# Eight-core hybrid decoder: the mixers of a tile in another order, scores by row halves, and spare banks in the first tile

### What is the reference?

```python
D_MODEL, SEQ, DEPTH, G, D_FF = 1024, 2048, 2, 256, 2816
for l in range(DEPTH):
    h = rmsnorm(x, norm_mix_pre[l])
    (a_b, a_c, a_u, b_p, c_q, c_f, c_i, c_g, d_a, d_g) = jnp.split(h @ w_in[l], 10, axis=-1)
    ya, buf = causal_dwconv(a_c * a_u, s_conv[:, l], conv_w[l])          # A, width 3
    ya = a_b * ya
    pooled, buf = multiscale_pool(b_p, s_pool[:, l], start_pos)          # B, windows 2, 4, 8, 16
    yb = einsum(pooled, pool_w[l]) * pool_scale[l]
    yc, st = hgrn2(c_q, c_f, c_i, c_g, lower[l], s_hgrn[:, l], hgrn_norm[l])   # C
    u = d_a * jax.nn.sigmoid(d_g)
    yd, buf = causal_dwconv(u, s_conf[:, l], conf_dw[l])                 # D, width 31
    yd = silu(layernorm(yd + conf_b[l], conf_ln_g[l], conf_ln_b[l]))
    x = x + rmsnorm(concatenate([ya, yb, yc, yd]) @ w_out[l], norm_mix_post[l])
    h = rmsnorm(x, norm_ffn_pre[l])
    x = x + rmsnorm((silu(h @ w_gate[l]) * (h @ w_up[l])) @ w_down[l], norm_ffn_post[l])

def hgrn2(zq, zf, zi, zg, lower, s0, norm_g):
    q = silu(zq);  f = lb + (1 - lb) * sigmoid(zf);  logf = log(max(f, F_MIN));  k = 1 - f;  v = zi
    # in chunks: b = cumsum(logf); scores q*exp(b) against k*exp(-b); state carried over
    o, s = hgrn2_scan(q, k, v, logf, s0)
    return headRMSNorm(o) * norm_g * silu(zg), s
```

### What was edited?

The order of the mixer steps is new: pool projections (bp) and the gated convolution (ac, au, ab) first; then the forget gate (cf) with its chain of steps (p1a to p1d, k1, s0) placed between the projections dg, da, cq, the values (v) and the output gate (gg); then the wide convolution (cv) and its norm (zb, ln1 to ln4) between the chunks of the recurrence (ca, cb). Some groups move to other banks. In the first tile alone (`g == 0`) the projections ab and da take the idle feed-forward banks. The score matmuls take both of their banks first and then alternate between rows 0 to 63 and 64 to 127. GpSimd waits for four pieces of x, not eight, ahead of the first weight. The tables of PLACES are new for all three engines.

```diff
--- before.py
+++ after.py
@@ -155,18 +155,15 @@
 def mixer_steps(g):
 
     st = [("sq", g, q) for q in range(4)] + [("stats", g, 1)] + [("h", g, q) for q in range(4)]
-    a = [("ac", g, 0), ("au", g, 0), ("ab", g, 0), ("ac", g, 1), ("ab2", g, 0), ("au", g, 1), ("ab", g, 1), ("bp", g, 0),
-         ("ab2", g, 1), ("pa", g, 0), ("dg", g, 0), ("da", g, 0), ("pb", g, 0), ("bp", g, 1), ("da2", g, 0), ("dg", g, 1),
-         ("da", g, 1), ("pa", g, 1), ("da2", g, 1), ("pb", g, 1)]
-    if g % NTILE == 0:
-        a = a[:2] + [("dw", g)] + a[2:]
-    st += a
-    st += [("bw", g, 0), ("cq", g, 0), ("bw", g, 1), ("cf", g, 0), ("cv", g, 0), ("cq", g, 1), ("cv", g, 1), ("zb", g, 0), ("cf", g, 1)]
-    st += [("p1a", g), ("zb", g, 1), ("ln1", g), ("p1b", g, 0), ("p1b", g, 1), ("ln2", g), ("p1c", g, 0), ("p1c", g, 1), ("ln3", g),
-           ("k1", g), ("p1d", g, 0), ("p1d", g, 1), ("s0", g), ("ln4", g)]
-    st += [("gg", g, 0), ("gg", g, 1), ("v", g, 0), ("v", g, 1), ("v", g, 2)]
-    st += [("ca", g, 0), ("ca", g, 1), ("cb", g, 0), ("ca", g, 2), ("cb", g, 1), ("ca", g, 3), ("cb", g, 2), ("ca", g, 4),
-           ("cb", g, 3), ("cb", g, 4), ("hq", g), ("hn", g), ("hm", g)]
+    dw = [("dw", g)] if g % NTILE == 0 else []
+    st += [("bp", g, 0), ("bp", g, 1), ("ac", g, 0), ("pa", g, 0), ("au", g, 0), ("pb", g, 0), ("ab", g, 0), ("pa", g, 1), ("ac", g, 1),
+           ("ab2", g, 0), ("au", g, 1), ("pb", g, 1), ("ab", g, 1), ("ab2", g, 1)] + dw
+    st += [("bw", g, 0), ("cf", g, 0), ("bw", g, 1), ("cf", g, 1), ("dg", g, 0), ("p1a", g), ("da", g, 0), ("p1b", g, 0), ("dg", g, 1),
+           ("p1b", g, 1), ("da", g, 1), ("cq", g, 0), ("cq", g, 1), ("p1c", g, 0), ("p1c", g, 1), ("k1", g), ("p1d", g, 0), ("p1d", g, 1),
+           ("s0", g), ("v", g, 0), ("v", g, 1), ("v", g, 2), ("gg", g, 0), ("gg", g, 1), ("da2", g, 0), ("da2", g, 1)]
+    st += [("cv", g, 0), ("cv", g, 1), ("ca", g, 0), ("zb", g, 0), ("ca", g, 1), ("zb", g, 1), ("cb", g, 0), ("ca", g, 2), ("cb", g, 1),
+           ("ln1", g), ("ca", g, 3), ("cb", g, 2), ("ln2", g), ("ca", g, 4), ("cb", g, 3), ("ln3", g), ("cb", g, 4), ("ln4", g),
+           ("hq", g), ("hn", g), ("hm", g)]
     st += [("wo", g, m) for m in range(8)] + [("stats", g, 2)] + [("r2", g, k) for k in range(9)]
     st += [("stats", g, 3)] + [("h3", g, q) for q in range(4)]
     return st
@@ -189,38 +186,38 @@
 PLACES = {
     "PE": (
         "",
-        "90000502303021401104230c001000200121111111122062a00000050000",
-        "0d000000000000000005000055b100090c1100004111111112208a000000",
...
         "",
     ),
     "ACT": (
         "",
-        "900000703030205010106030404060100040202020100408040303050000",
-        "00900000000010101010500070e01010804040605020020205000a030302",
...
         "",
     ),
     "DVE": (
         "",
-        "06020602040303010b00020003030b000002020202030000000000000000",
-        "0102020102060000000002030a080a020003030b02020000000000000000",
...
         "",
     ),
 }
@@ -484,6 +481,9 @@
         tallies += [t for b_ in x_in for t in b_] + sh_in + udx_in + wb_out + outs
         mbank, fbank = Banks(PM), Banks(PF)
 
+        def spare(g):
+            return fbank if g == 0 else mbank
+
         def unit(*name):
             return WR[:, slot_of[name], :]
 
@@ -513,7 +513,7 @@
                 pool.dma(copy, WR[:, slot, 0:w]).then_inc(wb_out[n % NWB], ("wb", n))
                 stored[(name[0] // NTILE,) + name[1:]] = n
 
-            for k in range(8):
+            for k in range(4):
                 pool.wait_ge(x_in[0][k], ("x", 0))
             for i, (name, slot) in enumerate(units):
                 unit_key = (name[0] // NTILE,) + name[1:]
@@ -546,8 +546,8 @@
                     mm = two_halves(f, ONEB[:], src[:, k], k, 8)
                 mm.then_inc(pe_done, ("nst", kind, g))
 
-            def proj(g, name, group, bank, reader, key):
-                f = mbank.take(pe, group, bank, 2, reader, key)
+            def proj(g, name, group, bank, reader, key, banks=mbank):
+                f = banks.take(pe, group, bank, 2, reader, key)
                 wait_unit(pe, g, *name)
                 u = unit(g, *name)
                 for k in range(8):
@@ -562,16 +562,16 @@
                 proj(g, ("in", 4 + c), ("Au", g, c), (0, 2)[c], dve_done, ("ua", g, c))
 
             def ab(g, c):
-                proj(g, ("in", 0 + c), ("Ab", g, c), (2, 0)[c], dve_done, ("mixA", g, c))
+                proj(g, ("in", 0 + c), ("Ab", g, c), (2, 0)[c], dve_done, ("mixA", g, c), spare(g))
 
             def bp(g, c):
                 proj(g, ("in", 6 + c), ("Bp", g, c), (2, 0)[c], act_done, ("pb", g, c))
 
             def dg(g, c):
-                proj(g, ("in", 18 + c), ("Dg", g, c), (0, 2)[c], act_done, ("sig", g, c))
+                proj(g, ("in", 18 + c), ("Dg", g, c), (2, 2)[c], act_done, ("sig", g, c))
 
             def da(g, c):
-                proj(g, ("in", 16 + c), ("Da", g, c), (2, 0)[c], dve_done, ("ud", g, c))
+                proj(g, ("in", 16 + c), ("Da", g, c), (2, 0)[c] if g == 0 else 0, dve_done, ("ud", g, c), spare(g))
 
             def bw(g, c):
                 f = mbank.take(pe, ("Bw", g, c), 2, 2, act_done, ("mixB", g, c))
@@ -589,7 +589,7 @@
                 mm.then_inc(pe_done, ("Dc", g, c))
 
             def cq(g, p):
-                proj(g, ("in", 8 + p), ("Cq", g, p), 0, act_done, ("q", g, p))
+                proj(g, ("in", 8 + p), ("Cq", g, p), (2, 0)[p], act_done, ("q", g, p))
 
             def cf(g, p):
                 proj(g, ("in", 10 + p), ("Cf", g, p), 0, act_done, ("f", g, p))
@@ -613,7 +613,7 @@
                 vs = slot_of[(g, "in", 12)]
                 wait_unit(pe, g, "in", 12)
                 wait_unit(pe, g, "in", 13)
-                f = mbank.take(pe, ("V", g, q), q, 1, act_done, ("v", g, q))
+                f = mbank.take(pe, ("V", g, q), (2, 3, 0)[q], 1, act_done, ("v", g, q))
                 for i, ch in enumerate(((0, 1), (2, 3), (4,))[q]):
                     lo, n = (CHUNK[ch], 128) if ch < 4 else (256, 32)
                     for k in range(8):
@@ -630,18 +630,20 @@
                     pe.wait_ge(dve_done, ("KT", g, p))
                     t = pe.transpose(f[0:n, p * 128:(p + 1) * 128], KT[:, p, lo:lo + n], IDB)
                 t.then_inc(pe_done, ("TK", g, ch))
+                f = [mbank.take(pe, ("S", g, ch, h), h, 1, dve_done, ("at", g, ch, h)) for h in range(2)]
+                rows = [slice(h * 64, (h + 1) * 64) for h in range(2)]
+                for p in range(2):
+                    pe.wait_ge(dve_done, ("QT", g, p))
+                    if ch < 4:
+                        for h, r in enumerate(rows):
+                            pe.matmul(f[h][0:64, p * 128:p * 128 + 64], KT[r, p, lo:lo + 64], QT[r, p, lo:lo + 64], True, True)
+                        mm = [pe.matmul(f[h][:, p * 128 + 64:p * 128 + 128], KT[r, p, lo:lo + 128], QT[r, p, lo + 64:lo + 128], True, True)
+                              for h, r in enumerate(rows)]
+                    else:
+                        mm = [pe.matmul(f[h][0:32, p * 128:p * 128 + 32], KT[r, p, lo:lo + 32], QT[r, p, lo:lo + 32], True, True)
+                              for h, r in enumerate(rows)]
                 for h in range(2):
-                    r = slice(h * 64, (h + 1) * 64)
-                    f = mbank.take(pe, ("S", g, ch, h), h, 1, dve_done, ("at", g, ch, h))
-                    for p in range(2):
-                        pe.wait_ge(dve_done, ("QT", g, p))
-                        if ch < 4:
-                            pe.matmul(f[0:64, p * 128:p * 128 + 64], KT[r, p, lo:lo + 64], QT[r, p, lo:lo + 64], True, True)
-                            mm = pe.matmul(f[:, p * 128 + 64:p * 128 + 128], KT[r, p, lo:lo + 128], QT[r, p, lo + 64:lo + 128],
-                                           True, True)
-                        else:
-                            mm = pe.matmul(f[0:32, p * 128:p * 128 + 32], KT[r, p, lo:lo + 32], QT[r, p, lo:lo + 32], True, True)
-                    mm.then_inc(pe_done, ("S", g, ch, h))
+                    mm[h].then_inc(pe_done, ("S", g, ch, h))
 
             def cb(g, ch):
                 e = ch % 2
@@ -984,7 +986,7 @@
                     dve.wait_ge(cpa_out, ("cpa", 0))
                 dve.copy(CARA[:, c, :], UAp[:, c, 512:514]).then_inc(dve_done)
                 dve.copy(STGA[:, c, 4 * t:4 * t + 4], UAs[:, c, :, 8:10]).then_inc(dve_done, ("stga", g, c))
-                f = mbank.of(("Ab", g, c))
+                f = spare(g).of(("Ab", g, c))
                 dve.wait_ge(pe_done, ("Ab", g, c))
                 dve.wait_ge(dve_done, ("accs", g, c, 2))
                 dve.tt(prompt(MIX[:, c]), halves(ACC[:, c]), ps_prompt(f), ALU.mult).then_inc(dve_done)
@@ -1046,7 +1048,7 @@
 
             def da(g, c):
                 t, l = g % NTILE, g // NTILE
-                f = mbank.of(("Da", g, c))
+                f = spare(g).of(("Da", g, c))
                 if t == 0:
```

(30 more changed lines are left out.)

### What does the profiler show before the change?

The page is one execution under the profiler, slowest core; times in us unless marked ns, Lnnn a source line. Parts: engine busy times, 40 slices in busy tenths (PEclk is TensorE's granted clock), DMA queues, the critical chain, the costliest instruction groups (busy, mean ns, idle before and its releaser), DMA issues.

```text
span 1773.1 us, 38032 instructions; the slowest of 8 cores (1762.5 to 1773.1 us)
## 1 busy us (share of the span) xinstructions
PE 1634.5 (92%) x14064; PEld 1307.9 (74%) x14064; DVE 844.2 (48%) x1790; ACT 756.2 (43%) x1182; POOL 516.8 (29%) x966
## 2 busy tenths in 40 slices
PE   4666999999999999999999979999999999999995
PEld 3444877888778787788778756788877888778884
DVE  5455554345533564355552635527464357435312
ACT  2445273533635326443455323644363532744111
POOL 2312433223234222223323333323222422222220
PEclk9867999999999999999999989999999999999998
DMA  9924998776569754349846998857656885434542
GB/s 211 229 60 107 216 203 184 116 215 193 148 150 210 228 158 143 118 150 230 234 116 169 200 247 200 155 117 195 197 158 126 197 277 156 130 120 135 181 130 100
DMA packets 128564, 301.71 MB, mean 170 GB/s; under 512 B 23424, under 2 KB 36864, under 8 KB 128384
## 3 DMA queue, kind: packets, MB, share of 16 engines
q0 software_dynamic: 92192, 246.67, 57.6%
q1 hardware_dynamic: 36192, 52.60, 9.5%
HBM read 282.48 MB, written 70.97 MB: 199 GB/s over the span
## 4 chain that ended last, share of the span: by engine, by line
PE 73%; ACT 6%; DVE 6%; SPq 6%; DMA 5%; issue 4%; DVEq 0%; ACTq 0%; POOL 0%; POOLq 0%
PE pf L94 45%; PE pm L94 27%; SPq L130 6%; ACT L100 3%; DMA XB<-x 2%; DMA WR<-w_in_u 1%; DVE FFR L103 1%; DMA UDX<-FFR 1%; DVE HF L111 1%; DVE NTMP L111 1%; ACT RSTM L100 1%; ACT TMPF L100 1%; DVE MR L114 1%; DVE MR L103 1%; DMA XB<-xT 1%
## 5 line engine op out<-in xcount | busy, mean ns | idle before, releaser
L94 PE MATMUL pf<-HF,WR 128*128 128x272 bf16 x5632 | 682.7, 280 | 18.7 <-ACT TMPF L100 9.8
L94 PEld LDWEIGHTS pf<-HF,WR 128*128 128x128 bf16 x5632 | 546.3, 98 | 132.6 <-issue 30.3
L130 POOL DMA_DIRECT2D WR<-wb x520 | 279.5, 539 | 742.2 <-PE pf L94 450.2
L94 PE MATMUL pf<-ACTB,WR 128*128 128x272 bf16 x2816 | 335.8, 279 | 0.4 <-DMA WR<-w_down_u 0.4
L94 PEld LDWEIGHTS pf<-ACTB,WR 128*128 128x128 bf16 x2816 | 273.2, 98 | 52.3 <-issue 1.8
L94 PE MATMUL pm<-H,WR 128*128 128x272 bf16 x2304 | 287.6, 283 | 23.3 <-DMA WR<-w_in_u 10.5
L94 PEld LDWEIGHTS pm<-H,WR 128*128 128x128 bf16 x2304 | 226.3, 99 | 79.4 <-issue 35.2
L103 DVE TENSOR_TENSOR ACTB<-pf,TMPF 128x544 bf16<-128x544 f32 x176 | 127.2, 723 | 281.5 <-PE pf L94 200.1
L100 ACT ACTIVATE TMPF<-pf 128x544 f32<-128x544 f32 x176 | 109.4, 622 | 242.0 <-PE pf L94 240.3
L100 ACT ACT_TABLE_LOAD x125 | 160.4, 1283 | 120.0 <-PE pm L94 73.9
L100 ACT ACTIVATE MR<-pm 128x544 f32<-128x544 f32 (+4 forms) x184 | 94.0, 523 | 197.9 <-PE pm L94 197.6
(11 more groups left out here) (118 smaller groups left out, 1329.6 us busy)
## 6 DMA issues: line engine op xcount, KB each, us to landing
WR<-wb POOLq DMA_DIRECT2D x488, 256.0 KB, 3.6
wb<-WR POOLq DMA_DIRECT2D x176, 256.0 KB, 6.7
WR<-w_down_u POOLq DMA_DIRECT2D x64, 256.0 KB, 6.0
WR<-w_gate_u POOLq DMA_DIRECT2D x48, 256.0 KB, 6.3
WR<-w_up_u POOLq DMA_DIRECT2D x48, 256.0 KB, 6.5
WR<-w_in_u POOLq DMA_DIRECT2D x40, 256.0 KB, 9.3
XB<-xT SPq DMA_DIRECT2D x32, 272.0 KB, 9.4
x<-FFR SPq DMA_DIRECT2D x32, 272.0 KB, 11.0
```

The costliest lines, as they stand in the source:

```text
L94: return Ins(self.h and self.h.matmul(out, lhsT=lhsT, rhs=rhs, start=start, stop=stop))
L130: return Ins(self.h and self.h.dma_start(out=out, in_=in_))
```

### What were the times without the change?

| | |
|---|---|
| time, median of 3 | 1779.79 us (1775.75 to 1779.99) |
| profiled execution | 1774.67 us, span 1773.1 us |
| spans of the 8 cores | 1762.5 to 1773.1 us |
| granted TensorE clock, mean | 0.973 to 0.976 |
| PE busy | 1634.5 us (92%) |
| PEld busy | 1307.9 us (74%) |
| DVE busy | 844.2 us (48%) |
| ACT busy | 756.2 us (43%) |
| POOL busy | 516.8 us (29%) |
| chain that ended last | PE 73%, ACT 6%, DVE 6%, SPq 6%, DMA 5% |

### What was predicted before the run?

TensorE was taken to bound the kernel. Gains of 8 + 9 + 14 + 12 = 43 us, with 9 us set against them, gave 1780 - 34 = 1746 us, 8 times in 10 between 1724 and 1770.

### Did it help?

New time over old: 0.9761, so faster.

The changed kernel takes 1735.91 us (median; 1777.72 us for the kernel before beside it), a ratio of 0.9761 (95% interval 0.9747 to 0.9775): 42 us less. The forecast was 1746 us, with 1724 to 1770 as its range.

A forecast was written before the change was run, and what follows sets the result against it.

The forecast's parts named there:

- TensorE bounds the kernel: Whole kernel: TensorE is busy 1634.5 of 1773.1 us, so only its own time and its waits count.
- most of the idle time lies in the first tile: TensorE's remaining idle time lies mostly in the first tile, which has no feed-forward work beside it.
- The convolution's wait for its spread input goes (8 us): Tiles two to eight: placed after gate chain and value projection, the convolution loses 8 of its 9.4 us wait.
- the value projection's wait for banks goes (9 us): Tiles two to eight: ahead of the gate activations, on banks freed earlier, it loses 9 of 11.6 us wait.
- Scores in opposite row halves overlap in pairs: Score matmuls alternating row halves overlap in pairs: 0.5 us a chunk, times 28 chunks, 14 us; without overlap about 1760 us.
- The first tile gains 12 us: First tile: waits of value projection, pooling result and first weights shrink; weights set the pace, so 12 us, scores included.
- the pooling result's wait of 6.5 us: First tile: TensorE's 6.5 us wait for the pooling result goes, counted within the 12 us.
- the part of the 6.0 us for the first weights: First tile: part of TensorE's 6.0 us wait for the first weights goes, counted within the 12 us.
- The opposite case: Every tile: the gated convolution's banks wait for VectorE, seven times 6.5 us; 45 us eats all the gain: 1782 us.
- 9 us against the sum for denser groups: Denser projection groups on two pairs of banks, and score matmuls waiting for both banks, cost 9 us.

### Why was the prediction right, and which terms were off?

The main cause of the 42 us is the new order of the steps in tiles two to eight. With the order, its tables and its banks alone (old scores, no spare banks) the kernel took 1746.7 us where the kernel before took 1772.8 us beside it: 26 us. Adding the spare banks of the first tile and the shorter wait for x made it 33 us (1741.9 against 1775.2), 7 us more. Adding the scores by row halves made it the changed kernel's 42 us (1735.9 against 1777.7), 9 us more. One profiled execution of each, as a mean of eight cores, gives steps of 25, 6 and 6 us. So each step is good to a few microseconds. The order, its tables and its banks were only run together.

- *TensorE bounds the kernel, so its busy time and its waits are the whole sum.* Right. The span fell by 39.8 us, 21.1 of busy time and 18.7 of idle time. But the remark that most of the idle time lies in the first tile was wrong: before, 65 us lie ahead of the first feed-forward and 69 us behind it (mean of eight cores), and the order took 21 of those 69.
- *The convolution's wait for its spread input goes (8 us), and the value projection's wait for banks goes (9 us).* Right in size together: the waits went from 9.4 to 3.3 us and from 11.6 to 0. The reason given for the second, that the values now come ahead of the gate, does not save the time. With that swap alone, in the old order, the value projection no longer idled, but the kernel took 1790.2 us, 15 us slower, and the wait reappeared at the output gate (9.3 us for ScalarE's copies of V) and at the chunk's transposes (6.7 us). What held the banks was ScalarE's queue: in its timeline the decay chain, the convolution's norm and the feed-forward's gate stand ahead of these reads. In the new order the chain begins before five more projections and the norm comes after the gate. With the chain's first steps put back behind those projections, a wait of 8.9 us for the copies of V appeared at the output gate. That the values also moved to other banks was not run by itself.
- *Scores in opposite row halves overlap in pairs, 0.5 us a chunk, 14 us in tiles two to eight.* The instructions did this: eight matmuls went from 1.17 to 0.64 us and their loads from 1.06 to 0.53 us, and 0.53 us a chunk, times 28 chunks, is 14.8 us. As time it held only in the old order (1754.9 us with this edit alone, 20 us less than before). On top of the new order it gave 6 to 9 us: of the 14.8 us some 4 were given back as waits, among them those for weights and for the spread input, and 3 as lower granted clock. Why the clock is lower there was not tested.
- *The first tile gains 12 us, bounded by the weights.* Mis-sized: 6 us (first feed-forward at 166.1 before, 160.2 us after). On the slowest cores the value projection's wait fell from 8.9 to 3.2 us and the pooling result's wait of 6.5 us went, as forecast. But of the changed kernel's first 155 us TensorE spent 10.9 us waiting for weights, 7.2 before, and 4.2 us for the convolution's spread input, 0.8 before (means of eight cores). That the weights set the pace there holds only with the spare banks, to which the sum gave no term: without them the first feed-forward of the changed kernel started at 167.3 us, behind waits of 5.35 and 6.53 us for VectorE and with only 1.9 us of waits for weights. The first mixer projection did not start earlier (21.2 us before, 21.8 after, mean of eight cores), so asking for four pieces of x instead of eight did not move it, and the part of the 6.0 us for the first weights did not go.
- *The opposite case, waits for VectorE by the gated convolution in every tile.* The mechanism is real, but only in the first tile and only without the spare banks; with feed-forward matmuls between the projections it didn't come up.
- *9 us against the sum for denser groups.* About that was lost, elsewhere: as a mean of eight cores, gate and up weights were waited for 7.0 us before and 11.1 us after, and the chunk's transposes wait 5.3 us (2.7 for ScalarE, 2.6 for VectorE) where they waited for nothing before.

The total came out near (34 us forecast, 42 measured) in part by luck, because errors met: the order was worth 25 or 26 us, more than its two waits of 17 us less the 9 set against them; the first tile gave 6 us and not 12, and the scores 6 to 9 us and not 14.

What stays open: the order alone also cut busy time by 5 us from the first feed-forward on (1531.7 to 1526.3), with the same matmuls. Of it 2.7 us are in the wide convolution's and 2.5 in the mixer projections' matmuls, and no run tells why. Of the 21 us of idle time that it removed, the chain's place explains about half and the convolution's place, by the waits (9.4 to 0.9 us, mean of eight cores), some 8. The parts of the order were not run one by one, and the tables of PLACES not without the order.

### What carries over to other kernels?

- A wait named after a bank's reader can be a wait for that reader's whole queue. Before moving the waiting matmul, look at what stands ahead of the read on the engine that does it, and move that. Moving the matmul alone took the wait along here.
- When several edits all pay on one engine, their gains need not add: what one removes, other waits or the clock may take back. Price each on top of the others, not on the kernel before.
- Small matmuls that use half of the rows should alternate between the halves, each half with a bank of its own (both kernels had that; a shared bank was not tried). A pipeline's lone first tile should use banks that stand idle until the second.

### What did the hardware show that was not expected?

- Eight score matmuls of 64 rows: 1.17 us with four in a row in one row half, 0.64 us with the halves alternating. The Trainium skill's "TensorEngine Tiling (Array Packing)", section "Gotcha 1: PSUM Pressure", has different row tiles write to different PSUM banks; both kernels write each half to a bank of its own, and the changed kernel takes both banks ahead of the first pair. No run here shows what a shared bank would do.
- The granted clock differs between kernels of nearly the same work. From 200 to 1700 us the lost full-speed time, a mean of eight cores in one execution each, was 6.4 us before, 5.1 us with the new scores alone, 6.8 us with the new order alone, 10.4 us in the changed kernel and 12.6 us with the values ahead of the gate in the old order. (It is one less the granted clock, summed over stretches of 50 us.) Such differences are half as large as some of the effects studied here.
- A shorter first tile doesn't arrive whole at the end. Of the 7 us that the spare banks gave there, 4 were left in the span, mean of eight cores (5 by the medians).
